# Summing the two expert rows of each token as token rows ahead of the transpose, between two layers of a hybrid MoE block

## What was changed

TensorE no longer multiplies by diagonals, and the two VectorE instructions that built them are gone. ScalarE scales the first gathered row of a tile by its weight, in place (first_row); VectorE multiplies the second row by its weight and adds the first (pair); TensorE transposes the eight blocks of the sum into the same PSUM banks. In the loops of both engines the new instruction for tile i + 1 stands at the head of turn i.

```diff
--- before.py
+++ after.py
@@ -752,10 +752,6 @@
 
         def sq_tile(i):
             return ar(M_GU[1] + (i % 2) * D, D).rearrange("p (c n) -> p c n", c=DC)
-
-        def w_diag(k, t):
-            n = k * NT + t
-            return rows[:, n * P:(n + 1) * P] if n < DC else ar(A_F + 7144 + (n - DC) * P, P)
 
         restok = ar(A_F, 4 * D).rearrange("p (b n) -> p b n", b=4)
         def residual(t):
@@ -1632,16 +1628,13 @@
                                          stop=(c == DC - 1), skip_group_check=True)
                     last.then_inc(S("sq_used"), 1)
 
-                pe.wait_ge(S("diag_ready"), 1)
                 for t in range(NT):
-                    pe.wait_ge(S(f"g_in{t % 4}"), 32 * (t // 4 + 1))
+                    pe.wait_ge(S("pair_d"), t + 1)
                     if t >= 2:
                         pe.wait_ge(S("hup"), t - 1)
                     for c in range(DC):
-                        for k in range(TOPK):
-                            last = pe.matmul(PS[:, 4 + 2 * (t % 2) + c // 4, (c % 4) * P:(c % 4 + 1) * P],
-                                             r12(t, k)[:, c * P:(c + 1) * P], w_diag(k, t), start=(k == 0), stop=(k == TOPK - 1),
-                                             skip_group_check=True)
+                        last = pe.transpose(PS[:, 4 + 2 * (t % 2) + c // 4, (c % 4) * P:(c % 4 + 1) * P],
+                                            r12(t, 0)[:, c * P:(c + 1) * P], ident)
                     last.then_inc(S("comb_ps"), 1)
                     if t:
                         tile_sums(t - 1)
@@ -1705,7 +1698,15 @@
 
             def tile_norm():
 
+                def first_row(t):
+                    act.wait_ge(S(f"g_in{t % 4}"), 32 * (t // 4 + 1))
+                    act.activation(r12(t, 0), r12(t, 0), ACT.Copy, scale=wtok[:, t:t + 1]).then_inc(S("row_a"), 1)
+
+                act.wait_ge(S("wtok_ready"), 1)
+                first_row(0)
                 for i in range(NT + 1):
+                    if i + 1 < NT:
+                        first_row(i + 1)
                     if i:
                         t = i - 1
                         act.wait_ge(S("var_done"), var_base(1, 0) + i)
@@ -2811,11 +2812,6 @@
                     for i in range(MOD_ROUTE, MOD_LATE):
                         mod_sum(i)
                     mod_scale(0, 4 * MOD_P, 48, [])
-                    dve.wait_ge(S("wtok_ready"), 1)
-                    for n0, n in ((0, DC), (DC, TOPK * NT - DC)):
-                        v = w_diag(n0 // NT, n0 % NT)
-                        last = dve.tensor_tensor(bc(v, (P, n), (1, P)), bc(ident, (0, n), (1, P)), bc(wtok[:, n0:n0 + 1], (1, n), (0, P)), mul)
-                    last.then_inc(S("diag_ready"), 1)
                     mod_scale(1, 0, 4 * MOD_NORM, [0])
                 gt = first_sub(L, TAIL_I[L]) if TAIL_I[L] < NI[L] else NS[L]
 
@@ -2874,7 +2870,16 @@
                 dve.memset(raw[:, :, 0:2], 0.0)
                 dve.memset(raw[:, :, 2 + CTX:6 + CTX], 0.0)
                 dve.memset(raw[:, :, RAWW - 2:RAWW], 0.0).then_inc(S("pads_ready"), 1)
+                def pair(t):
+                    dve.wait_ge(S("row_a"), t + 1)
+                    dve.wait_ge(S("wtok_ready"), 1)
+                    dve.scalar_tensor_tensor(out=r12(t, 0), in0=r12(t, 1), scalar=wtok[:, NT + t:NT + t + 1], in1=r12(t, 0), op0=mul,
+                                             op1=ALU.add).then_inc(S("pair_d"), 1)
+
+                pair(0)
                 for i in range(NT + 1):
+                    if i + 1 < NT:
+                        pair(i + 1)
                     if i < NT:
                         dve.wait_ge(S("comb_ps"), i + 1)
                         s = 1 if i < CT else 0
```

## The computation

```python
def _hier_moe(h, w_group, b_group, w_expert, b_expert, w_gate, w_up, w_down):
    ...
    e_w = jax.nn.softmax(e_top_l, axis=-1) * g_top_p
    expert_idx = g_top * MOE_EPG + e_top
    return _moe_dispatch(h, expert_idx, e_w.astype(h.dtype), w_gate, w_up, w_down)

def reference(x, c, ctx, ...):
    ...
    for layer in range(DEPTH):
        ctx_out = layer < DEPTH - 1
        mod_l = jnp.split((silu_c @ w_mod[layer] + b_mod[layer])[:, None, :], 6, axis=-1)
        mod_c = jnp.split(silu_cc @ w_mod[layer] + b_mod[layer], 6, axis=-1)
        a_lat = _rmsnorm(h_lat, g_mix[layer]) * (1 + mod_l[1]) + mod_l[0]
        a_ctx = _rmsnorm(h_ctx, g_mix[layer]) * (1 + mod_c[1]) + mod_c[0]
        p_lat = jnp.split(a_lat @ w_in[layer], SPLIT_AT, axis=-1)
        ...
            y = _hier_moe(jnp.concatenate([f_ctx, f_lat], axis=0), *moe_p)
            h_ctx = h_ctx + mod_c[5] * y[:n_ctx_tok].reshape(bsz, n_ctx, d_model)
            y_lat = y[n_ctx_tok:]
        ...
        h_lat = h_lat + mod_l[5] * y_lat.reshape(bsz, n_lat, d_model)
    return h_lat
```

## The kernel as it stood

| what | before |
| --- | --- |
| time, median of three runs (lowest to highest) | 1918.63 us (1915.46 to 1919.95) |
| profiled execution's own time (span, first to last instruction) | 1916.7 us |
| TensorE matmul busy | 1780.5 us (93%) |
| VectorE busy | 779.6 us (41%) |
| ScalarE busy | 549.1 us (29%) |
| GpSimd busy | 130.8 us (7%) |
| chain of waits that ended last, by engine | PE 80%, DVE 8%, DMA 6%, ACT 3% |

### One profiled run, no edit

The page is one execution under the profiler, slowest core; times in us unless marked ns, Lnnn a source line. Parts: engine busy times, 40 slices in busy tenths (PEclk is TensorE's granted clock), DMA queues, the critical chain, the costliest instruction groups (busy, mean ns, idle before and its releaser), DMA issues.

```text
span 1916.7 us, 36987 instructions
## 1 busy us (share of the span) xinstructions
PE 1780.5 (93%) x15976; PEld 1122.7 (59%) x15976; DVE 779.6 (41%) x1663; ACT 549.1 (29%) x1207; POOL 130.8 (7%) x126
## 2 busy tenths in 40 slices
PE   6999999899889999999998999999899898999973
PEld 3554568577554655555554765547576685555532
DVE  4425644678811541111111541733778425111112
ACT  3113314467611411111110523232567323000000
POOL 0002200000101000000001000200000110000001
PEclk9999999999989999999999999999999999999987
DMA  9612110390252787788989413111000407999996
GB/s 379 256 59 99 44 34 23 112 291 16 89 219 89 300 323 268 275 300 316 392 341 351 156 37 102 45 33 55 23 1 1 178 7 299 356 392 394 364 398 223
DMA packets 156202, 365.94 MB, mean 191 GB/s; under 512 B 11984, under 2 KB 74632, under 8 KB 155784
## 3 DMA queue, kind: packets, MB, share of 16 engines
q1 hardware_dynamic: 132920, 321.62, 45.3%
q0 software_dynamic: 6640, 23.60, 3.8%
q10 hardware_dynamic: 16480, 18.36, 2.7%
HBM read 323.13 MB, written 40.42 MB: 190 GB/s over the span
## 4 chain that ended last, share of the span: by engine, by line
PE 80%; DVE 8%; DMA 6%; ACT 3%; issue 1%; SPq 1%; POOL 0%; ACTq 0%; POOLq 0%; DVEq 0%
PE ps L1514 16%; PE ps L1071 16%; PE ps L1537 9%; PE ps L1374 7%; PE ps L1056 6%; PE ps L1181 4%; PE ps L1215 3%; DMA arena<-in_moe_w_gu 3%; PE ps L1247 2%; PE ps L1239 2%; PE ps L1016 2%; PE ps L1495 1%; DMA arena<-in_w_mod 1%; DVE att_small L2323 1%; PE ps L1524 1%
## 5 line engine op out<-in xcount | busy, mean ns | idle before, releaser
L1514 PE MATMUL ps<-arena 128*32 128x256 f32 x6080 | 348.6, 382 | 10.1 <-DMA arena<-in_moe_w_gu 7.3
L1071 PE MATMUL ps<-arena 128*128 128x256 f32 (+2 forms) x1056 | 344.9, 483 | 0.0
L1514 PEld LDWEIGHTS ps<-arena 128*32 128x32 f32 x6080 | 200.8, 111 | 140.0 <-issue 11.1
L1071 PEld LDWEIGHTS ps<-arena 128*128 128x128 f32 x1056 | 198.5, 190 | 127.6 <-issue 114.5
L2790 DVE TENSOR_TENSOR arena<-ps,arena 128x128 f32<-128x128 f32 x95 | 27.7, 291 | 421.3 <-ACT arena L2026 421.3
L1537 PE MATMUL ps<-arena 128*32 128x256 f32 x3040 | 183.1, 382 | 0.0
L1374 PE MATMUL ps<-arena 128*128 128x256 f32 (+1 forms) x512 | 140.3, 434 | 2.0 <-DVE arena L2421 2.0
L2026 ACT ACTIVATE arena<-ps 128x128 f32<-128x128 f32 x95 | 26.3, 277 | 376.8 <-PE ps L1514 376.8
L1181 PE MATMUL ps<-arena 32*128 32x256 f32 (+5 forms) x528 | 130.2, 507 | 3.1 <-ACT arena L1864 2.4
L1916 ACT ACTIVATE arena<-ps,att_small 128x768 f32<-128x768 f32 (+2 forms) x160 | 123.1, 772 | 25.0 <-DVE att_small L2323 23.9
L1537 PEld LDWEIGHTS ps<-arena 128*32 128x32 f32 x3040 | 89.6, 110 | 61.0 <-issue 1.0
(11 more groups left out here) (382 smaller groups left out, 2027.2 us busy)
## 6 DMA issues: line engine op xcount, KB each, us to landing
arena<-in_moe_w_gu SPq DMA_DIRECT2D x32, 4096.0 KB, 20.4
arena<-in_moe_w_down SPq DMA_DIRECT2D x32, 2048.0 KB, 12.1
arena<-in_w_mod SPq DMA_DIRECT2D x24, 2048.0 KB, 17.2
y_rows<-zeros_t SPq DMA_DIRECT2D x2, 9216.0 KB, 52.0
arena<-in_w_in SPq DMA_DIRECT2D x6, 2048.0 KB, 7.9
arena<-in_w_in SPq DMA_DIRECT2D x8, 1024.0 KB, 5.8
y_rows<-arena ACTq DMA_DIRECT2D x80, 96.0 KB, 7.8
arena<-in_w_out SPq DMA_DIRECT2D x4, 1536.0 KB, 8.0
```

What stands on the lines that cost most here:

```text
L1071: last = pe.matmul(PS[:, 4 + k % 2, 0:ch[2]], aT[:, c, t * P:(t + 1) * P], wbuf[:, j % 2, c, 0:ch[2]], start=(c == 0), stop=(c == DC - 1))
L1514: last = pe.matmul(PS[32 * q:32 * q + 32, 2 + g % 2, 0:2 * P], xT(item_par(L, k))[:, a:a + SUB], gate_up_cols(ring_e(L, r), c, q), start=( ...
```

## Measured

The edit cost 0.89% of the run time.

The kernel became slower: 1936.33 us, the median of four runs (1931.89 to 1938.47), against 1917.47 us for the kernel before, the median of four runs (1915.46 to 1919.95). The ratio is 1.0089, 95% interval 1.0069 to 1.0108; the quotient of the two medians, 1.0098, lies inside that interval. So the loss is just under 1%, and clear of the spread.

A forecast was written before the change was run, and what follows sets the result against it. The prediction took a ScalarE-VectorE loop over token tiles to bound the time between the layers, with TensorE bounding layer 1. Three longer turns (15 us) plus a slower start (1 us) gave +16 us: 1934.5 us, in 1929 to 1939.

The forecast's parts named there:

- What bounds the stretch: Between the layers: a token-tile loop closed by ScalarE and VectorE, not TensorE, sets the time, at 5.73 us a turn.
- The ring: Loop between layers: scaling, pair sum, residual add and variance join the 5.73 us turn, making 10.4, about 10.7 with handoffs.
- The sizes of the passes: Added passes over 1024 elements, from rows of the same size: about 1.04 us on ScalarE, 1.23 us on VectorE.
- Three turns and the head: Before layer 1: three turns delay its start by 15 us; at the head, an earlier first tile's gain is given back.
- the first matmuls of layer 1: First sixteen matmuls of layer 1, 8.80 us before: slower start after more TensorE idling, put at 1 us, a guess.
- The total: Whole kernel: +16 us, 1934.5 us, in 1929 to 1939; chance 0.93 for slower, 0.04 within 0.2%, 0.03 faster.

The follow-up runs named there:

- run 13: Not a label but part of "run 13 more times": the kernel before, unchanged, in 13 runs; median 1920.35 us.

## Afterwards

### Why the prediction was right, and where a term missed

The main cause: the new scaling stands in ScalarE's queue behind the modulation of an earlier tile, and VectorE waits for it ahead of the residual add. This ties all the work of both engines into one ring, and a turn of the loop over token tiles grew from 5.73 to 10.49 us. With the scaling alone moved ahead of the modulation, a tile earlier, and every instruction kept, the turn was 6.06 us and the kernel took 1922.2 us, a ratio of 1.0011 (0.9999 to 1.0022) to the kernel before, where the change as made has 1.0089 (1.0069 to 1.0108). So the move takes away nearly all of the loss, but the change gains nothing even then: VectorE's own work, with the new pass in it, sets a turn that is still 0.3 us longer than before.

- *What bounds the stretch.* The prediction said that ScalarE and VectorE close the loop between the layers and TensorE does not. For the turns that held: with TensorE's matmuls all put back and the two passes left in their places, the turn was 10.49 us again and the kernel took 1939.74 us; with the passes taken out and TensorE only transposing, the turn was 5.73 us, as before the change. The busy share would have misled here, and the margin was small. Before the change TensorE was busy for the whole 17.18 us of three turns, and went through a tile in 5.36 us, as the start of its sums of squares (L1631) in two tiles shows:

```profile
1066.32 1.95 PE L1631 MATMUL ps<-arena,consts 128*128 128x128 f32 x16
...
1071.68 1.95 PE L1631 MATMUL ps<-arena,consts 128*128 128x128 f32 x16
```

In the head, from the first gather to the first modulation, TensorE did bound: there the chain of waits before the change ran through its matmuls for the first two tiles.

```profile
1050.85 10.26 PE ps L1642 x64
```

With TensorE only transposing and no passes, the head was 4.6 us shorter, once.

- *The ring.* The prediction added scaling, pair sum, residual add and variance to the old turn of 5.73 us and came to 10.4, or 10.7 with handoffs. The turn measured 10.49 us. The chain of waits shows the four pieces that joined: 1.05, 1.28, 2.07 and 0.21 us, 4.61 of the 4.76 us gained. A little under half of it (2.28 us) is no new work: the add and the variance ran beside the modulation before and now wait for it. VectorE stood 4.4 us in each turn, ScalarE 3.6 us. The Trainium skill, "PSUM — Partial Sum Buffer", section "Engine vs sequencer instructions", says that the queues of ScalarE and VectorE are strict FIFO, so that the add can't pass a pair sum that waits. The trace agrees: the add came behind the pair sum and its 4.4 us of waiting in each of the three turns.

- *The sizes of the passes.* They were taken from instructions of the same size, 1.04 us on ScalarE and 1.23 on VectorE, and measured 1.13 and 1.28. The Trainium skill, "ScalarE: Activation LUTs", section "What ACT_TABLE_LOAD costs", puts 186 ns plus 0.833 ns an element on an activation with immediate operands and about 93 ns more on each operand that is a column of per-partition values. That is 1.04 us for the square and 1.13 for the scaling by a column of weights, an estimate from that page for 1024 elements; the trace agrees with both. On the chain the scaling counts 1.05 us, as it begins some 0.1 us before the modulation ahead of it has ended.

- *Three turns and the head.* The prediction had 15 us for the three turns that stand before layer 1 and nothing for the head. The turns cost 14.3 us and the head 0.7, in sum 15.0: the stretch from the first gather to layer 1 went from 42.60 to 57.60 us. The first tile was indeed summed sooner, its residual add beginning 12.24 us behind the first gather instead of 13.47, and the next scaling and pair sum, on the chain with 1.05 and 1.28 us ahead of the second tile's add, took back more than that.

- *The step that failed: the first matmuls of layer 1.* A slower start of TensorE after more idling was put at +1 us, a guess without a row. It went the other way: the first sixteen matmuls took 7.10 us in the kernel after and 8.80 before, so the term measured -1.7 us. The windows before (us, width, busy by engine and instruction count, granted clock, DMA share, GB/s), the three turns and then those matmuls:

```profile
1066.17:1083.35 17.18, 17.18 (x156) 17.18 (x156) 13.60 (x34) 13.00 (x30) 0.00 (x0) 1.00 0.54 193
1086.69:1095.49 8.80, 8.80 (x18) 3.87 (x19) 2.18 (x2) 4.18 (x10) 0.20 (x1) 0.81 0.15 60
```

and after:

```profile
1069.36:1100.83 31.47, 15.52 (x69) 13.54 (x68) 17.27 (x37) 16.44 (x33) 0.00 (x0) 0.56 0.24 86
1104.17:1111.27 7.10, 7.10 (x18) 3.28 (x19) 2.18 (x2) 4.18 (x10) 0.20 (x1) 1.00 0.21 75
```

The granted clock in the three turns fell from 1.00 to 0.56, with TensorE busy for 15.52 of 31.47 us instead of all the time, and yet the sixteen matmuls ran at 1.00 behind it, the level of 2.4 GHz, and at 0.81 before, a mix of 2.4 and 1.2 GHz. The sign of this term could not be read from how idle the engine had been.

- *The total.* The prediction was 1934.5 us with a range of 1929 to 1939; measured were 1936.33 us, 18.9 more than before by the medians and 13.2 to 20.7 more by the interval. The stretch and the first matmuls together explain 15.0 - 1.7 = 13.3 us of it, the low end of that interval, where the prediction had 16 us for the same terms. That the total came within 1.8 us of the forecast is therefore luck in part: some 5.6 us at the median come from where the prediction had no term, and were not pinned to a wait. The kernel before, run 13 more times, had a median of 1920.35 us; against that the change costs 16.0 us, and 2.7 us are left.

The parts that the change does not touch differ by as much from one execution to another: from the end of the first sixteen matmuls to the end of the span it is 821.2 us in the profile before, 825.3 after and 819.8 with the scaling moved, and the last two run the same instructions there. One piece may be systematic. Between 110 and 130 us behind the start of layer 1 the granted clock was 1.00 before and with the scaling moved, but 0.96 and then 0.87, in two stretches of 10 us, in the kernel after, and 1.00 and 0.83 with the passes put beside all the old matmuls. The input projection of layer 1, in which that lies, ended about 1.5 us later in these two kernels, the two with the turn of 10.49 us, counted from the end of the first sixteen matmuls. Whether that comes of the longer turn stays open.

### What to carry to other kernels

When work is put into a loop that two in-order engines close between them, write down the order of each queue and follow the waits around once: an instruction that waits at the head of a queue holds all that stands behind it, and here 2.28 us of old work joined the ring along with 2.33 us of new. Put the producer ahead of the long instruction of its own engine, a tile earlier if its buffers allow; that one move was worth 4.4 us a turn. Work taken from an engine that does not set the turn is worth what it saves at the head of the loop, once: here at most 4.6 us, although that engine had been busy all the time.

### What the hardware did that was not expected

The first sixteen matmuls of layer 1 took 8.80 us before and 7.10 after. They took 7.10 us with the scaling moved and with the passes beside all the old matmuls, 8.52 with the transposes alone, and 9.14 with passes of half the length. Neither the clock ahead of them nor TensorE's share of work tells which: in the three turns just ahead the granted clock was 1.00 before and 0.56 after, and of the two kernels with all the old matmuls one has 8.80 and the other 7.10 us. The idle time of TensorE just ahead does not tell either, with 2.34 us in front of 8.80, 2.57 in front of 7.10, and 0.89 in front of both 7.10 and 9.14. These runs do not show what decides it.
